# Turning one sample's cached keys beside the first pair of the prompt attention, with the order of two page requests swapped

## The chip, the cores and the metric

The kernel runs on one core of one Trainium2 chip. The metric is the time of one execution on the device in microseconds (us); the median of several executions is taken. A core has five engines that run programs of their own and meet at semaphores: TensorE (PE, with its weight loads as PEld), VectorE (DVE), ScalarE (ACT), GpSimd (POOL) and SyncE (SP), which only issues transfers here.

## The reference

One inference step of a decoder trunk with two layers, for a prompt of 256 tokens and for eight samples with four new tokens each and 1024 tokens of paged cache. All of it is fp32. The change lies in the second layer, whose attention has three branches (compressed, selected and sliding-window keys) for 16 query heads on 4 key heads. Cut to what matters:

```python
x = x + even_layer_mixer(rms_norm(x))           # layer 0
x = x + swiglu(rms_norm(x))
proj = rms_norm(x) @ w_in                       # layer 1: q, six kinds of k and v, gates
k_cmp, v_cmp = compress_blocks(past + new keys and values)
s_c = q @ k_cmp;  o_c = softmax(s_c) @ v_cmp;   imp = p_c @ cover
s_s = q @ k_sel;  o_s = softmax(s_s) @ v_sel    # k_sel: blocks of 64 keys with the highest imp
s_w = q @ k_win;  o_w = softmax(s_w) @ v_win    # the last 512 keys
o = g[0] * o_c + g[1] * o_s + g[2] * o_w
x = x + o @ w_out
x = x + swiglu(rms_norm(x))
```

The prompt has no past; a sample's keys come from its eight pages of 128 tokens, named by a page table, and from its window state.

## The kernel before, in words

The engines' programs are written out by hand, one function for each engine, and meet at semaphores that only count up. TensorE multiplies, and turns tiles (a transposition is a matmul with the identity, line 512, in the helper `turn`). ScalarE and VectorE carry results from the eight PSUM banks `ps[0..7]` to SBUF.

**Transfers.** All weights and cached pages pass through a ring of three slots. The list `plan` is written out in the order in which the blocks are used; block number i takes slot i mod 3 and may be requested when block i - 3 is released, which each entry of `plan` states as a semaphore and a value. SyncE goes through the list in order, waits for the release and issues; `take` is the reader's side, which waits until a block has landed. For the second layer's cached keys `k1` and values `v1` of a sample the work is halved: SyncE issues pages 0 to 3 and the window state, five transfers; GpSimd issues pages 4 to 7, four transfers, in a loop of its own over the same list (line 2123), which stands in its program behind the stores of the new keys, the gates' way through DRAM (`gate_scratch`) and the spreading of the samples' queries into `qb1` (line 2113). `take` waits for both halves. In front of `k1` 0 and `k1` 1 in the list stand the last part of the input projection and the weights `w1` of the prompt's compression.

**Layer 1 on TensorE.** Input projection; compression of the prompt's keys (`compress_prompt`); the prompt attention (`prompt1`); then the samples. In `prompt1` the heads go in eight pairs: `scores(0)` first, then a loop of scores of the next pair, values of the pair before (`values`) and the turning of two heads' weights (`turn_w`). Scores go to banks 0 to 3, turned weights to 4 to 6, values to 7. VectorE adds the masks and takes the maxima (`first`), ScalarE takes the exponentials (`probs`, line 1313), VectorE scales by sum and gate (`second`, line 1878), TensorE turns, ScalarE copies the turned weights to `PTp` (`keep`, line 1109) and later the output (`keep_out`).

**The samples** are worked on in four groups of two. First come the scores on the compressed keys (`compressed_and_new(0)`). Then the keys of samples 0 and 1 are turned: `turn_k1` makes six turns for a sample, each of four transposes into bank 6 or 7, and ScalarE and VectorE (`keep_k1`, line 1892 on VectorE) bring each to `KT`. For an even sample the two share the copies, for an odd one ScalarE makes all six. `KT[:, 0]` shares its place in SBUF with `PTp`, `KT[:, 1]` doesn't. Then follows `importance(0)` (line 986), a product on the softmax of the compressed scores, which VectorE (`cmp_rows`, line 1904) and ScalarE (`exp_compressed`, line 1343) make; then group by group scores (`scores_k1`, line 978) with the turns of the next even sample between them, values of the group before (`values1`, line 1017), and the turns of the next odd sample. Behind the four groups come output projection and FFN.

Of the kernel before, what the change touches and what calls it, by code (L numbers as in the profile page):

```python
# [103 lines left out]
def trunk(nc, off, x_prompt, x_sample, cache_kv0, cache_kv1, state_win, page_table, w_in0, w_out0, w_in1, w_out1,  # L104
# [3 lines left out]
    with ctx:  # L108
# [152 lines left out]
        plan = []  # L261
# [73 lines left out]
                plan.append((("w1", 0), p_h, 1))  # L335
            plan.append((("in", 1, n), in_p[1], 3 * (i + 1)))
        plan.append((("w1", 1), p_h, 3))
        order = [("k1", 0), ("k1", 1)]
        for g in range(4):
            order += [("k1", 2 * g + 2)] if g < 3 else []  # L340
            order += [("v1", 2 * g - 2), ("v1", 2 * g - 1)] if g >= 1 else []
            order += [("k1", 2 * g + 3)] if g < 3 else []
        order += [("v1", 6), ("v1", 7)]
        for kind, b in order:
            plan.append(((kind, b),) + ((k_p[2], 6 * (b + 1)) if kind == "k1" else (v_c[1], 2 * (b // 2) + 2)))
        ffn_plan(1)

        place, landed, fill = {}, {}, [0] * SLOTS
# [65 lines left out]
        def kept_k1(eng, b, i):  # L414

            if b % 2 == 0 and i % 2 == 1:
                eng.wait_ge(k_d[2], 3 * (b // 2) + i // 2 + 1)
            else:
                eng.wait_ge(k_a[2], 9 * (b // 2) + (3 + i + 1 if b % 2 else i // 2 + 1))

# [87 lines left out]
        def _(pe):  # L508
# [378 lines left out]
            def prompt1():  # L887
                def scores(j):
                    if j >= 1:
                        pe.wait_ge(a_m[1], 4 * j - 1)  # L890
                    kv = j // 2
                    q = [qT[64 * e:64 * e + 64, j, :] for e in range(2)]
                    for br in range(2):
                        k = [kT[64 * e:64 * e + 64, 4 * br + kv, :] for e in range(2)]
                        for e in range(2):
                            mm(ps[2 * e + br][:, 0:P], q[e][:, 0:P], k[e][:, 0:P], start=True, stop=True)
                        for e in range(2):
                            mm(ps[2 * e + br][:, P:3 * P], q[e][:, P:2 * P], k[e][:, 0:2 * P], start=True, stop=True)
                    for t in range(2):
                        for e in range(2):  # L900
                            last = mm(ps[2 * e][:, 384 + t * NCP:384 + (t + 1) * NCP], q[e][:, t * P:(t + 1) * P],
                                      kcp[64 * e:64 * e + 64, kv, :], start=True, stop=True)
                            if t == 1:
                                last.then_inc(a_s[1], 1)

                def turn_w(h):
                    pe.wait_ge(a_w[1], h + 1)
                    if h >= 1:
                        pe.wait_ge(a_te[1], h)
                    W = R[:, h % 3, :]  # L910
                    for br in range(2):
                        for j in range(3):
                            turn(ps[4 + br][:, j * P:(j + 1) * P], W[:, br * 384 + j * P:br * 384 + (j + 1) * P])
                    for t in range(2):
                        last = turn(ps[6][0:NCP, t * P:(t + 1) * P], W[:, 768 + t * NCP:768 + (t + 1) * NCP])
                    last.then_inc(a_t[1], 1)

                def values(j):
                    pe.wait_ge(a_te[1], 2 * j + 2)
                    if j >= 1:  # L920
                        pe.wait_ge(a_oe[1], j)
                    kv = j // 2
                    o = [ps[7][64 * e:64 * e + 64, 0:TP] for e in range(2)]
                    X = [PTp[:, e, :] for e in range(2)]
                    for e in range(2):
                        mm(o[e], vcp[0:NCP, kv * HD:(kv + 1) * HD], X[e][0:NCP, 768:1024], start=True, stop=False)
                    for br in range(2):
                        v = NQ1 + (3 + 2 * br) * KVW + kv * HD
                        for e in range(2):
                            mm(o[e], proj[:, 0, v:v + HD], X[e][:, br * 384:br * 384 + 256], start=False, stop=False)  # L930
                        for e in range(2):
                            last = mm(o[e][:, P:2 * P], proj[:, 1, v:v + HD], X[e][:, br * 384 + 256:br * 384 + 384],
                                      start=False, stop=br == 1)
                            if br == 1:
                                last.then_inc(a_pv[1], 1)

                scores(0)
                for j in range(NH // 2 + 1):
                    if j + 1 < NH // 2:
                        scores(j + 1)  # L940
                    if j >= 1:
                        values(j - 1)
                    if j < NH // 2:
                        turn_w(2 * j)
                        turn_w(2 * j + 1)
# [15 lines left out]
            def turn_k1(src, b, i):  # L961

                if i >= 2:
                    kept_k1(pe, b, i - 2)
                elif b == 1 or (b >= 3 and b % 2 == 1):
                    kept_k1(pe, b - 1, i + 4)
                for r in range(4):
                    a = ((4 * (i % 2) + r) * KVW + (i // 2) * P) if i < 4 else (NPG + r) * KVW + (i - 4) * P
                    last = turn(ps[6 + i % 2][:, r * P:(r + 1) * P], src[:, a:a + P])
                last.then_inc(k_p[2], 1)  # L970
# [91 lines left out]
            pe.wait_ge(a_oe[1], 8)  # L1062
            pe.wait_ge(qb_d[1], 1)
            compressed_and_new(0)
            for b in range(2):
                src = take(pe, "k1", b)
                for i in range(6):
                    turn_k1(src, b, i)
            importance(0)
            for g in range(4):  # L1070
                if g < 3:
# [33 lines left out]
        def _(act):  # L1105
# [245 lines left out]

            def keep_k1(b):
                for i in range(0, 6, 2 - b % 2):
                    act.wait_ge(k_p[2], 6 * b + i + 1)
                    if b >= 2:
                        act.wait_ge(k_s[1], 12 * (b // 2 - 1) + 2 * i + 1 + b % 2)
                    copy(KT[:, b % 2, i, :], ps[6 + i % 2][:, :]).then_inc(k_a[2], 1)
# [47 lines left out]
            for k in range(2):  # L1405
                act.wait_ge(p_h, 2 * k + 1)
                copy(hid_rows[0:63, k, :], ps[PCMP_BANKS[k]][0:63, 0:CH]).then_inc(p_he, 1)
                if k == 0:
                    keep_qk(1, (8, 9, 10))
                act.wait_ge(p_h, 2 * k + 2)  # L1410
                for hf in range(2):
                    j = 2 * k + hf
                    last = f(hidp[:, j, 0:63], ps[7 - k][:, hf * 64:hf * 64 + 63], ACT.Silu, bias=cb[:, j:j + 1])
                last.then_inc(p_he, 1)
            prompt1()
            keep_k1(0)
            keep_k1(1)
            exp_compressed(0)
            for g in range(4):
                if g < 3:  # L1420
# [20 lines left out]
        def _(dve):  # L1441
# [444 lines left out]

            def keep_k1(b):
                for i in range(1, 6, 2):
                    dve.wait_ge(k_p[2], 6 * b + i + 1)
                    if b >= 2:  # L1890
                        dve.wait_ge(k_s[1], 12 * (b // 2 - 1) + 2 * i + 1)
                    v.tensor_copy(KT[:, 0, i, :], ps[7][:, :]).then_inc(k_d[2], 1)
# [270 lines left out]
```

## Time and profile before

| what | us |
|---|---|
| median of 3 runs | 1401.43 |
| lowest and highest | 1399.24, 1411.8 |
| the profiled execution, on the device | 1401.84 |
| its span in the profile | 1400.1 |

The busy shares over the span are TensorE 91%, VectorE 56%, ScalarE 24%, GpSimd 17%. The profile page has six parts: the engines' busy time; the span in 40 slices with the TensorE clock that was granted (1.00 is 2.4 GHz, 0.50 is 1.2 GHz) and the transfers; the queues; the chain of work that ended last, followed back from the end; the costliest groups of instructions by line and tile; and the transfers' issues. Rows of busy time by stretch give its start and end, its length, then for each engine its busy us with the count of instructions, then the granted clock and the transfers. Beside the page the trace can be asked for a timeline, for the busy time in given stretches, for waits and for the transfers issued in a stretch. In the second layer the input projection ends near 897, the prompt attention lies between 919.3 and 997.9, the samples' attention ends at 1123.9.

### The profile page before, as it was taken

The numbers are of one execution on the slowest core, as the hardware profiler recorded it, in microseconds if no ns is written. First come the engines' busy times: TensorE is split into PE (matmuls) and PEld (weight loads), VectorE is DVE, ScalarE is ACT, GpSimd is POOL, SyncE is SP. The second block draws the span as 40 slices with busy tenths as digits, with TensorE's granted clock in tenths as the row PEclk, the third lists the DMA queues.
The fourth block names the chain that finished last, engine by engine and source line by source line (L and its number), as shares of the span: only waits on it lengthen the run. The fifth ranks groups of instructions, "written<-read, shape, count | busy, mean of one in ns | idle before, by whom it ended". The sixth has DMA issues, their size and how long they took to land.

```text
span 1400.1 us, 26283 instructions
## 1 busy us (share of the span) xinstructions
PE 1277.7 (91%) x10100; PEld 1027.8 (73%) x10100; DVE 778.9 (56%) x1632; ACT 342.8 (24%) x897; POOL 243.5 (17%) x327
## 2 busy tenths in 40 slices
PE   7996898958998989999999999977788799999996
PEld 4453576737887789799999955655455478999996
DVE  2805545575567572476875448559343218767742
ACT  2124534423432221100000011359533211000000
POOL 1103000052422330111211111250113121121100
PEclk9998799979999999999999999979999899999999
DMA  8337697886637561354526433350246654543350
GB/s 303 128 118 276 191 344 273 274 278 229 194 132 246 195 230 43 120 172 130 181 85 205 162 121 121 114 140 1 74 149 214 213 180 141 161 156 127 125 166 34
DMA packets 150783, 236.12 MB, mean 169 GB/s; under 512 B 10594, under 2 KB 113250, under 8 KB 150242
## 3 DMA queue, kind: packets, MB, share of 16 engines
q1 hardware_dynamic: 138290, 201.91, 43.6%
q0 software_dynamic: 8208, 30.44, 6.5%
q10 hardware_dynamic: 4160, 2.10, 0.5%
q8 instruction: 80, 1.31, 0.4%
q14 instruction: 45, 0.37, 0.1%
HBM read 229.09 MB, written 13.64 MB: 173 GB/s over the span
## 4 chain that ended last, share of the span: by engine, by line
PE 80%; DVE 4%; DMA 4%; ACT 4%; SPq 3%; issue 3%; POOL 0%; POOLq 0%; DVEq 0%; ACTq 0%
PE ps L756 20%; PE ps L547 11%; PE ps L781 11%; PE ps L512 10%; PE ps L847 8%; PE ps L722 5%; PE ps L652 2%; PE ps L734 2%; DMA ring<-in_cache_kv 2%; SPq L394 2%; ACT big L1109 2%; PE ps L978 2%; SPq L504 2%; PE ps L553 1%; PE ps L704 1%
## 5 line engine op out<-in xcount | busy, mean ns | idle before, releaser
L512 PE MATMUL ps<-ct,ring 128*128 128x128 f32 x960 | 145.7, 291 | 30.6 <-issue 9.4
L847 PE MATMUL ps<-big,proj 128*128 128x168 f32 (+1 forms) x1024 | 164.4, 314 | 3.6 <-DVE big L1790 3.6
L512 PEld LDWEIGHTS ps<-ct,ring 128*128 128x128 f32 x960 | 112.5, 148 | 71.2 <-issue 46.4
L547 PE MATMUL ps<-ring,xT 128*128 128x512 f32 (+1 forms) x384 | 158.8, 569 | 0.6 <-DMA ring<-in_w_in 0.6
L847 PEld LDWEIGHTS ps<-big,proj 128*128 128x128 f32 x1024 | 152.7, 195 | 8.5 <-issue 8.0
L547 PEld LDWEIGHTS ps<-ring,xT 128*128 128x128 f32 x384 | 69.3, 190 | 77.8 <-issue 76.4
L756 PE MATMUL ps<-kT,proj 128*128 128x144 f32 x960 | 124.2, 286 | 0.0
L756 PEld LDWEIGHTS ps<-kT,proj 128*128 128x128 f32 x960 | 120.3, 190 | 0.0
L1109 ACT ACTIVATE big<-ps 128x512 f32<-128x512 f32 (+3 forms) x172 | 87.7, 533 | 108.9 <-PE ps L512 108.2
L2051 POOL TENSOR_TENSOR big<-rows 128x576 f32<-128x576 f32 x22 | 51.0, 2320 | 261.4 <-DVE rows L1686 228.0
L756 PE MATMUL ps<-xT,ring 128*128 128x144 f32 x640 | 85.0, 286 | 0.0
L2080 POOL DMA_DIRECT2D ring<-in_cache_kv x64 | 34.7, 544 | 278.8 <-PE ps L704 155.7
L756 PEld LDWEIGHTS ps<-xT,ring 128*128 128x128 f32 x640 | 81.3, 190 | 0.2
L1271 ACT ACTIVATE rows<-rows 128x576 f32<-128x576 f32 x22 | 15.1, 685 | 266.0 <-DVE rows L1686 255.2
L1568 DVE COPY big<-ps 128x512 f32<-128x512 f32 x64 | 44.0, 691 | 56.7 <-PE ps L512 56.7
L1787 DVE TENSOR_TENSOR big<-kT 128x672 f32<-128x672 f32 x32 | 57.5, 1804 | 17.9 <-PE ps L847 17.6
L512 PE MATMUL ps<-ct,rows 128*128 128x128 f32 (+2 forms) x272 | 45.5, 307 | 22.0 <-DVE rows L1878 9.5
L722 PE MATMUL ps<-xT,ring 128*128 128x288 f32 x256 | 64.5, 414 | 0.9 <-ACT xT L1109 0.9
L722 PEld LDWEIGHTS ps<-xT,ring 128*128 128x128 f32 x256 | 49.5, 194 | 14.9 <-ACT xT L1109 1.1
L2123 POOL DMA_DIRECT2D ring<-in_cache_kv x64 | 34.4, 538 | 144.2 <-issue 80.6
L512 PEld LDWEIGHTS ps<-ct,rows 128*128 128x128 f32 (+2 forms) x272 | 31.3, 146 | 34.6 <-DVE rows L1878 11.1
L2038 POOL TENSOR_TENSOR big<-pq 128x672 f32<-128x672 f32 x32 | 48.8, 1551 | 37.8 <-ACT pq L1109 27.6
(296 smaller groups left out, 2095.8 us busy)
## 6 DMA issues: line engine op xcount, KB each, us to landing
ring<-in_cache_kv SPq DMA_DIRECT2D x128, 512.0 KB, 5.8
ring<-in_w_gu SPq DMA_DIRECT2D x44, 1024.0 KB, 7.7
ring<-in_w_in SPq DMA_DIRECT2D x11, 2048.0 KB, 7.9
ring<-in_w_down SPq DMA_DIRECT2D x16, 1408.0 KB, 6.5
ring<-in_cache_kv SPq DMA_DIRECT2D x128, 128.0 KB, 3.2
ring<-in_cache_kv POOLq DMA_DIRECT2D x128, 128.0 KB, 3.5
ring<-in_w_out SPq DMA_DIRECT2D x4, 2048.0 KB, 9.8
ring<-in_state_win SPq DMA_DIRECT2D x16, 512.0 KB, 5.5
```

What stands on the lines that cost most here:

```text
L512: return nc.tensor.transpose(out, in_, C("ident", 0, rows, rows))
L547: last = mm(ps[b + t][:, 0:w], xT[:, k, t * P:(t + 1) * P], src[:, k, :], start=k == 0, stop=k == KD - 1)
L722: last = mm(ps[4 + j][:, 0:T], src[:, k, j * P:(j + 1) * P], oT[:, k, :], start=k == 0, stop=k == KD - 1)
L756: last = mm(out[x], lhs[x][:, k, y, :], rhs[x][:, k, :], start=k == 0, stop=k == 3)
L781: last = mm(out[x], lhs[x][:, k, :], rhs[x][:, k, :], start=k == 0, stop=k == HK - 1)
L847: last = mm(cmp_out(u, si, n), w1s(s, o)[:, hf * P:(hf + 1) * P], XS[(4 * kp + si) % XB][:, o, 0:n], start=o == 0, stop=o == 7)
L1109: return f(out, in_, ACT.Copy)
L1568: v.tensor_copy(KT[:, cc % 2, p, :], ps[5 + i % 3][:, :]).then_inc(k_d[0], 1)
L1787: last = tt(X[:, :, 0:84].rearrange("p o (h m) -> p h o m", h=NKV), a, b, op)
L2038: nc.gpsimd.tensor_tensor(XS[(4 * kp + si) % XB][:, :, 84:168].rearrange("p o (h m) -> p h o m", h=NKV), a, b, op).then_inc(c_g, 1)
L2051: nc.gpsimd.tensor_tensor(big[:, 2 * T * n:2 * T * (n + 1)], R[:, 1, 0:2 * T], R[:, 2, 0:2 * T], ALU.mult).then_inc(u_e[l], 1)
L2080: pool.dma_start(dst, c[page(pool, b, pg), :, part, :].rearrange("g s n -> (g s) n")).then_inc(s_half[i % SLOTS], 16)
```

## The change

The keys of sample 1 are turned on TensorE directly behind the first pair's scores of the prompt attention, in place of behind the attention and sample 0. Their six copies stand on ScalarE ahead of the prompt's exponentials. TensorE waits for the last of these copies before it goes on, since banks 6 and 7 are needed. In `plan` the block of sample 1 comes before that of sample 0, and the release values are adapted: the first six turns now release sample 1's block, the next six sample 0's. Sample 0 stays where it was. Counts of semaphores are adapted on all sides.

```diff
-        order = [("k1", 0), ("k1", 1)]
+        order = [("k1", 1), ("k1", 0)]
...
-            plan.append(((kind, b),) + ((k_p[2], 6 * (b + 1)) if kind == "k1" else (v_c[1], 2 * (b // 2) + 2)))
+            plan.append(((kind, b),) + ((k_p[2], 6 * (b + 1 if b >= 2 else 2 - b)) if kind == "k1" else (v_c[1], 2 * (b // 2) + 2)))
...
             if b % 2 == 0 and i % 2 == 1:
                 eng.wait_ge(k_d[2], 3 * (b // 2) + i // 2 + 1)
+            elif b < 2:
+                eng.wait_ge(k_a[2], i + 1 if b else 6 + i // 2 + 1)
             else:
...
                 scores(0)
+                src = take(pe, "k1", 1)
+                for i in range(6):
+                    turn_k1(src, 1, i)
+                kept_k1(pe, 1, 5)
                 for j in range(NH // 2 + 1):
...
-                elif b == 1 or (b >= 3 and b % 2 == 1):
+                elif b == 0:
+                    kept_k1(pe, 1, i + 4)
+                elif b >= 3 and b % 2 == 1:
                     kept_k1(pe, b - 1, i + 4)
...
             compressed_and_new(0)
-            for b in range(2):
-                src = take(pe, "k1", b)
-                for i in range(6):
-                    turn_k1(src, b, i)
+            src = take(pe, "k1", 0)
+            for i in range(6):
+                turn_k1(src, 0, i)
             importance(0)
...
-                    act.wait_ge(k_p[2], 6 * b + i + 1)
+                    act.wait_ge(k_p[2], (6 * b if b >= 2 else 6 - 6 * b) + i + 1)
...
+            keep_k1(1)
             prompt1()
             keep_k1(0)
-            keep_k1(1)
             exp_compressed(0)
...
-                    dve.wait_ge(k_p[2], 6 * b + i + 1)
+                    dve.wait_ge(k_p[2], (6 * b if b >= 2 else 6 - 6 * b) + i + 1)
```

## Rows read from the trace of the kernel before

**Rows 1.** The page's chain that ended last, its share of the span by engine.

```profile
PE 80%; DVE 4%; DMA 4%; ACT 4%; SPq 3%; issue 3%; POOL 0%; POOLq 0%; DVEq 0%; ACTq 0%
```

**Rows 2.** By stretch: length, busy PE, PEld, DVE, ACT, POOL, clock, DMA share, GB/s.

```profile
919.30:997.90 78.60, 57.49 (x480) 42.29 (x480) 60.35 (x198) 57.36 (x248) 12.00 (x32) 0.87 0.15 44
997.90:1009.30 11.40, 9.18 (x76) 6.64 (x76) 3.04 (x9) 5.70 (x12) 2.27 (x5) 1.00 0.26 79
```

**Rows 3.** Timeline, start of the prompt attention: start, us, engine, instructions, idle before.

```profile
922.05 0.79 PE L901 MATMUL ps<-kcp,qT 64*128 64x15 f32 x8
925.44 0.40 ACT L1313 ACTIVATE rows<-rows,st 128x128 f32<-128x128 f32 x1 [6.98 <-DVE st L1869]
928.35 1.13 DVE L1878 TENSOR_TENSOR rows<-rows,st 128x256 f32<-128x256 f32 x3
929.76 1.10 PE L512 MATMUL ps<-ct,rows 128*128 128x128 f32 x8
929.87 0.56 DVE L1862 TENSOR_TENSOR rows<-ps,ct 128x384 f32<-128x384 f32 x1 [0.39 <-PE ps L901]
```

**Rows 4.** Timeline of the queues that request the first block of keys.

```profile
913.01 0.44 SPq L504 DMA_DIRECT2D ring<-in_state_win  x1
...
924.26 3.96 POOL L2113 COPY pq<-qT 64x32 f32<-64x32 f32 x16
928.22 0.54 POOL L2123 DMA_DIRECT2D ring<-in_cache_kv  x1
...
931.73 0.54 POOL L2123 DMA_DIRECT2D ring<-in_cache_kv  x1 [0.62 <-issue]
```

**Rows 5.** Transfers issued near 913.0 and 931.7: size, us from issue to landing.

```profile
ring<-in_state_win SPq DMA_DIRECT2D x1, 512.0 KB, 6.2
...
ring<-in_cache_kv POOLq DMA_DIRECT2D x1, 128.0 KB, 2.4
```

**Rows 6.** Busy time of a stretch in the attention's start, columns as in rows 2.

```profile
935.00:940.00 5.00, 5.00 (x32) 3.70 (x30) 3.14 (x11) 3.46 (x15) 2.29 (x5) 0.50 0.35 109
```

**Rows 7.** The chain that ended last, in time: turns of weights, values.

```profile
933.84 1.97 PE ps L512 x8
...
939.34 1.05 PE ps L926 x4
...
943.14 1.04 PE ps L512 x8
...
964.07 0.65 PE ps L926 x4
...
966.17 1.04 PE ps L512 x8
```

**Rows 8.** Timeline behind the prompt attention: turns, copies, softmax of compressed scores, importance.

```profile
1000.62 6.83 PE L512 MATMUL ps<-ct,ring 128*128 128x128 f32 x40 [0.25 <-ACT big L1109]
...
1003.36 0.69 DVE L1892 COPY big<-ps 128x512 f32<-128x512 f32 x1 [0.75 <-PE ps L512]
...
1004.07 4.02 ACT L1109 ACTIVATE big<-ps 128x512 f32<-128x512 f32 x6 [0.81 <-PE ps L512]
...
1004.23 0.15 DVE L1904 TENSOR_SCALAR st<-st 128x1 f32<-128x1 f32 x1
...
1007.98 0.31 ACT L1343 ACTIVATE rows<-ps,st 128x63 f32<-128x63 f32 x1
...
1008.92 0.43 PE L986 MATMUL ps<-rows,ct 128*128 128x64 f32 x2 [1.47 <-DVE rows L1907]
```

**Rows 9.** Timeline of ScalarE ahead of the prompt attention: copies and table loads.

```profile
907.73 5.14 ACT L1109 ACTIVATE kT<-ps 64x512 f32<-64x512 f32 x9 [0.21 <-PE ps L512]
912.88 1.28 ACT L1413 ACT_TABLE_LOAD   x1
...
917.17 1.28 ACT L1313 ACT_TABLE_LOAD   x1
```

**Rows 10.** The waits between 890 and 1130: us in total, times, longest.

```profile
PE ps L1017 <- DMA ring<-in_state_win: 6.1, 1, 6.1
```

## The prediction

> **What bounds the kernel now.** I read the page first, then the chain of work that ended last around the prompt attention of the second layer, then its timeline engine by engine, then the transfers that its moved part needs.
>
> The chain is TensorE's for four fifths of the span [rows 1], but a change is worth what its own stage makes of it, and here two stages are touched. In the prompt attention (919.30 to 997.90) TensorE is busy 57.49 us of 78.60 and VectorE 60.35 [rows 2]: no engine is full, the stage is a ring of dependences between the four of them, and a late start of that ring is paid in full at its end. In the stretch behind it (997.90 to 1009.30), where both samples' keys are turned today, TensorE is busy 9.18 us of 11.40 [rows 2]: here twelve turns stand on the path, six of them the ones that move.
>
> The start of the prompt attention is the place to look at closely [rows 3]. TensorE ends the first pair's scores at 922.84. VectorE then prepares heads 0 and 1, ScalarE takes the first exponential at 925.44, VectorE's last product for head 0 runs from 928.35 to 929.48, TensorE turns its weights at 929.76. TensorE has a hole after 922.84, and the change puts six turns into it. The question is whether their data are there.
>
> They are not. A block of cached keys comes in two halves, and `take` waits for both. SyncE's half is requested first: its last transfer is issued at 913.01 and takes 6.2 us [rows 4, 5], so it is there at 919.2. GpSimd's half stands behind that engine's stores, the gates' round trip and sixteen copies that end at 928.22 [rows 4]. Only then are its four pages issued, the first at 928.22, the fourth at 931.73, which lands 2.4 us after its issue [rows 4, 5]: 934.13. Today nobody notices, as the keys are taken after 999. GpSimd's program is not changed, and its order of requests already puts the first block's pages first. "Requested first" therefore gives block 1 these times and block 0 the next four; it doesn't bring any request forward.
>
> **The change part by part.**
>
> *The new wait.* TensorE stands from 922.84 to 934.13, 11.3 us. Queued behind `take` on TensorE are all later scores, turns and values of the prompt attention. ScalarE has the six copies of `keep_k1(1)` ahead of its first exponential, so it stands too, and VectorE, with heads 0 and 1 prepared, waits for that exponential.
>
> *The six turns.* Each is four transposes and one 128x512 copy on ScalarE. The granted clock while TensorE works from 935 to 940 is 0.50, the lower level (1.2 GHz), after a hole in its work [rows 6]; behind the prompt attention it is 1.00 (2.4 GHz) [rows 2]. At the lower level eight transposes take 1.97 us [rows 7], so six turns take 3 x 1.97 = 5.9. At the higher, ten turns with their copies take 6.83 us [rows 8], so six take 4.1. ScalarE's copies come every 4.02 / 6 = 0.67 us [rows 8], and one of them follows the last turn. From pages to last copy: 5.9 + 0.67 = 6.6 us, or 4.1 + 0.67 = 4.8. I take 6.6, since TensorE will have done nothing for 11 us, as before the row at 0.50. The last copy ends at 934.13 + 6.6 = 940.7.
>
> *The exponential's table.* ScalarE reloads its function table directly ahead of the first use: copies end at 912.87, the load for the next function starts at 912.88 and takes 1.28 us [rows 9]. The load for the prompt's exponentials, 1.28 us at 917.17 [rows 9], is hidden today, as ScalarE waits until 925.44 anyway. Behind six copies it comes after them and before the exponential, in the open: 1.28 us (0 if it is still placed before the copies). The first exponential starts at 940.7 + 1.3 = 942.0 instead of 925.44: +16.6 us; with the higher clock and a hidden load it would be +13.5. The Trainium skill ("ScalarE: Activation LUTs", What ACT_TABLE_LOAD costs) adds a drain to each such switch and gives about 2.66 us in all. By it this delay would be 18.0 and the net sum 14.1 rather than 12.7; the row shows 1.28 with no gap ahead of it, and I go by the row.
>
> *Given back in the ring.* VectorE waits 0.39 us for the second pair's scores before head 2 [rows 3]. After the change these follow the turns directly while ScalarE still loads its table, so that wait goes: -0.4. The rest of the ring has the same instructions in the same order and moves as a whole.
>
> *Given back behind the prompt.* The last six turns there are gone. What then holds the importance product is not the turns but the softmax of the compressed scores: VectorE's last copy (1003.36) and its own maximum (ends 1004.38) don't move, as they follow block 0's turns; ScalarE's exponential stands today at 1007.98 only because six copies from 1004.07 stand before it [rows 8]. It can start at 1004.38, so the importance product (1008.92) and all scores behind it come 1007.98 - 1004.38 = 3.6 us earlier at most. I take 3.5. Bounds: 0 if something else holds that product, 4.1 if all six turns count.
>
> *Queues.* Block 3's slot is now free once block 1 is turned, so its nine transfers (five on SyncE, four on GpSimd) are issued in the prompt attention, behind those of the first three blocks. They delay nothing there, and nobody waits for block 3 later, so this is worth 0. The long waits for transfers in the decode part, 6.1 us the worst [rows 10], are for blocks whose request follows another block's release, and move along with it. The swapped order costs nothing: both blocks are requested back to back.
>
> *Sum.* 16.6 - 0.4 - 3.5 = +12.7 us. The profiled execution (span 1400.1) took 1401.84, so 1414.5; it lies 0.4 above the median of the runs shown, 1401.43, against which I predict 1414.1. That is 0.9% slower; a measurement of this kernel can tell about 1% (14.0 us) from no change.
>
> **The rivals.**
>
> *The clock comes back in the start-up.* Today TensorE's work from 933.84 to 943.14 is at the lower level: a turn of weights in 1.97, scores, values in 943.14 - 939.34 = 3.80 [rows 7]. At the higher level the turn takes 1.04 and the values 966.17 - 964.07 = 2.10 [rows 7], the scores between them (about 3.5) about half. That is 0.9 + 1.7 + 1.7 = 4.3 us. If the six turns bring the clock up and it holds, the net is 12.7 - 4.3 = +8.4, 1409.8. The Trainium skill ("TensorE: Matmul & The Clock Gate", What's actually happening) says so much: the engine is throttled by default and sustained activity releases it. Against its holding: between the weights of head 0, done at 930.86, and those of head 1 at 933.84 TensorE idles 3 us [rows 3, 7], which the change leaves as it is, and behind this hole the clock is at 0.50 today. Chance 0.14.
>
> *No wait (the other side).* If GpSimd's pages were there when the scores end, at 922.84, the turns and the load would put the first exponential at 922.84 + 6.6 + 1.3 = 930.7, +5.3 us, net 5.3 - 0.4 - 3.5 = +1.4: 1402.8, no slower that could be told. It decides at a landing 11.3 us earlier than today's. The issue times speak against it. Chance 0.04.
>
> *The table switch costs its drain too.* Net +14.1, 1415.5. Chance 0.08, for the rows show no such gap.
>
> *Nothing comes back behind the prompt.* If VectorE's chain or a lower clock in the shorter stretch holds the importance product, the 3.5 us stay: net +16.2, 1417.6. Against it: VectorE's maximum is ready at 1004.38 and waits for ScalarE [rows 8]. Chance 0.10.
>
> **How the numbers follow.** Forecast 0.60, with a range of its own from 1411 to 1417: the turns at either clock, the load hidden or not, and the clock in the stretches behind, which can differ by a microsecond or two either way. The four rivals take 0.36. The last 0.04 I can't tie to one mechanism: 0.03 of it is on the faster side, 0.01 no change. Slower by over 1% means above 1415.4: 0.18 of the forecast, 0.04 of the drain, 0.10 of the fourth rival: 0.32. Faster by over 1%: 0.03. Between: 0.65. The range, 1405 to 1419, holds the forecast and the rivals but for the second, with some 3 us about each.
>
> **What would show it.** TensorE idle from the first pair's scores until four GpSimd page transfers have landed, with their issue times as today. Six turns at about 0.98 us each. An activation table load between ScalarE's sixth copy and the first exponential. The prompt attention's end about 16 us later than today, the importance product 3.5 us closer to it. SyncE issuing block 3's pages in the prompt attention. I am wrong if GpSimd's first page goes out much before 928, if the first exponential starts well before 940, or if the prompt attention ends less than 12 us later.

## The result, and the profile after

The changed kernel took 1419.23 us (median of 4 runs) beside 1400.83 us for the kernel before (median of 4): a ratio of 1.0111, with a 95% interval from 1.0082 to 1.0139. Run once more, unchanged, it took 1417.16 us beside 1403.63: 1.0107, from 1.0066 to 1.0149. The ratios and intervals here and below are estimates of their own and not the quotients of the two medians beside them, from which they differ by up to 0.2%. The prediction was 1414.1 us, a ratio of 1.009, which lies in both intervals: the forecast's size is right.

The profiled execution's span is 1417.0 us. The chain that ended last, its share by engine, answers to [rows 1]:

```profile
PE 78%; DVE 5%; DMA 4%; ACT 4%; issue 3%; SPq 3%; POOL 2%; POOLq 0%; DVEq 0%; ACTq 0%
```

GpSimd has gone from 0% to 2%. Its work is not longer (busy 242.9 us, 243.5 before); it now stands on the chain. The timeline shows where (start, us, engine, line, instructions, idle time before and what ended it):

```profile
923.86 0.49 PE L898 MATMUL ps<-kT,qT 64*128 64x128 f32 x4 [1.05 <-DVE vcp L1845]
...
925.27 0.52 PE L903 MATMUL ps<-kcp,qT 64*128 64x15 f32 x8
...
929.23 3.91 POOL L2120 COPY pq<-qT 64x32 f32<-64x32 f32 x16
...
936.66 0.54 POOL L2130 DMA_DIRECT2D ring<-in_cache_kv  x1 [0.62 <-issue]
...
939.11 5.28 PE L514 MATMUL ps<-ct,ring 128*128 128x128 f32 x24 [13.32 <-DMA ring<-in_cache_kv]
...
943.83 1.19 ACT L1116 ACTIVATE big<-ps 128x512 f32<-128x512 f32 x2 [0.35 <-PE ps L514]
...
945.04 1.28 ACT L1320 ACT_TABLE_LOAD   x1
...
945.07 0.49 PE L898 MATMUL ps<-kT,qT 64*128 64x128 f32 x4 [0.69 <-ACT big L1116]
945.13 3.61 SPq L506 DMA_DIRECT2D ring<-in_cache_kv  x4
...
946.33 0.40 ACT L1320 ACTIVATE rows<-rows,st 128x128 f32<-128x128 f32 x1
...
947.12 0.54 POOL L2130 DMA_DIRECT2D ring<-in_cache_kv  x1 [0.63 <-issue]
...
954.24 1.97 PE L514 MATMUL ps<-ct,rows 128*128 128x128 f32 x8 [2.18 <-DVE rows L1885]
...
957.58 0.41 PE L898 MATMUL ps<-kT,qT 64*128 64x128 f32 x4
...
960.74 1.09 PE L514 MATMUL ps<-ct,rows 128*128 128x128 f32 x8
...
1015.60 0.44 PE L960 MATMUL ps<-kc,pq 128*64 128x63 f32 x4 [0.51 <-ACT xT L1116]
...
1020.99 0.69 DVE L1899 COPY big<-ps 128x512 f32<-128x512 f32 x1 [0.75 <-PE ps L514]
...
1022.04 0.31 ACT L1350 ACTIVATE rows<-ps,st 128x63 f32<-128x63 f32 x1 [1.15 <-DVE st L1911]
...
1022.99 0.69 PE L994 MATMUL ps<-rows,ct 128*128 128x64 f32 x2 [2.04 <-DVE rows L1914]
```

Read it from the top as a relay. TensorE ends the first pair's scores at 925.79 and stands 13.32 us, released by a transfer. That transfer is the fourth of GpSimd's pages, issued at 936.66; the four stand behind the same sixteen copies as in [rows 4]. Six turns follow, ScalarE's last two copies end at 945.02, the table load begins at 945.04, and the first exponential at 946.33. All the while VectorE has heads 0 and 1 ready. Behind the prompt attention, which ends at 1015.60, the six remaining turns are followed by VectorE's last copy, its maximum, ScalarE's exponential at 1022.04 and the importance product at 1022.99.

The transfer behind that wait, in the view of transfers issued near 936.66 (size, us from issue to landing), beside [rows 5]:

```profile
ring<-in_cache_kv POOLq DMA_DIRECT2D x1, 128.0 KB, 2.3
```

It lands at 936.66 + 2.3 = 939.0, and the first turn starts at 939.11.

The executions differ ahead of the change, those of one program too: the output projection of layer 0 begins at 546.73 and 550.64 in two traces of before, at 553.36 and 547.05 in two of after, with the same program up to there. So the traces are compared from the start of the first pair's scores, which in the trace of before is this row:

```profile
919.33 0.80 PE L896 MATMUL ps<-kT,qT 64*128 64x128 f32 x4 [1.05 <-DVE vcp L1838]
```

In after it is the first row of the timeline above (923.86), in its second trace 917.56. The end of the span lies 480.82 us behind it in before and 493.18 in after: the changed stretch costs 12.4 us. In the second executions it is 480.29 and 494.17: 13.9 us. The prediction's sum was 12.7. The medians differ by 18.4 and 13.5 us. Of the 16.9 us between the first two spans, 4.5 lie ahead of the first pair's scores; what makes them was not tied to a cause, and stays open.

The following landmarks are taken from the timelines of all kernels run, in us from the start of the first pair's scores. "Prompt end" is the start of the samples' scores on the compressed keys, "importance" the start of that product for the first and second group.

| kernel | first exponential | prompt end | importance 0 | importance 1 | end |
|---|---|---|---|---|---|
| before | 6.11 | 78.64 | 89.59 | 113.25 | 480.82 |
| before_again | 6.06 | 78.49 | 89.43 | 113.08 | 480.29 |
| after | 22.47 | 91.74 | 99.13 | 125.82 | 493.18 |
| after_again | 22.41 | 93.57 | 102.87 | 125.70 | 494.17 |
| wait_only | 4.65 | 85.54 | 96.49 | 120.04 | 487.35 |
| order_only | 4.53 | 75.96 | 89.36 | 112.89 | 480.38 |
| pool_first | 9.18 | 78.36 | 85.76 | 108.58 | 477.07 |
| table_first | 20.99 | 92.47 | 102.03 | 128.83 | 497.33 |
| pool_table | 6.23 | 78.81 | 88.34 | 115.13 | 483.30 |
| pool_table_filled | 7.78 | 79.45 | 89.21 | 111.94 | 479.49 |
| filled_behind | 21.96 | 93.43 | 103.11 | 125.83 | 494.07 |
| before_filled_start | 6.06 | 76.36 | 89.25 | 112.08 | 477.63 |

### The profile page after: what moved, and what is told of

It reads as the page before. It is cut to its first block, busy times and chain, and to the rows that moved or that the text cites. A ratio compares the mean times of both kernels' runs of the same rounds, so it can differ in the third digit from the quotient of the medians.

```text
span 1417.0 us, 26284 instructions
## 1 busy us (share of the span) xinstructions
PE 1277.7 (90%) x10100; PEld 1027.5 (73%) x10100; DVE 778.2 (55%) x1632; ACT 342.0 (24%) x897; POOL 242.9 (17%) x327
## 4 chain that ended last, share of the span: by engine, by line
PE 78%; DVE 5%; DMA 4%; ACT 4%; issue 3%; SPq 3%; POOL 2%; POOLq 0%; DVEq 0%; ACTq 0%
PE ps L758 19%; PE ps L549 11%; PE ps L783 11%; PE ps L514 11%; PE ps L849 8%; PE ps L724 5%; DMA ring<-in_cache_kv 3%; PE ps L654 2%; PE ps L736 2%; PE ps L986 2%; SPq L394 2%; ACT big L1116 2%; PE ps L706 1%; PE ps L555 1%; SPq L506 1%
## 5 line engine op out<-in xcount | busy, mean ns | idle before, releaser
L514 PE MATMUL ps<-ct,ring 128*128 128x128 f32 x960 | 150.0, 298 | 43.5 <-DMA ring<-in_cache_kv 22.4
L514 PEld LDWEIGHTS ps<-ct,ring 128*128 128x128 f32 x960 | 116.9, 152 | 84.7 <-issue 60.8
```

What stands on the lines that cost most here:

```text
L514: return nc.tensor.transpose(out, in_, C("ident", 0, rows, rows))
```

## The experiments

The theory: the price of the change is the wait for GpSimd's half of the block, with the turns and the table load behind it; without the wait the change is free. The rivals: the turns and the load cost as much wherever the pages are; the swapped order of requests costs something by itself; TensorE's clock, not the wait, sets what is paid.

**The kernels themselves, run again.** before_again is the kernel before, unchanged, as one more entry:

> The kernel before, unchanged, as a second execution. The profile of the changed kernel starts the first pair's scores 4.5 us later than the profile of before did, although nothing ahead of that is changed. Theory A (executions differ there by themselves, in the waits for pages of the first layer and in the granted clock): this execution too differs from the first one by some us at the first pair's scores, which started at 919.33. Theory B (the changed program shifts what lies ahead of it, by its other instruction layout): this one starts them within 1 us of 919.33, and every kernel made from the changed one near 923.9. The time lies within 0.5% of the kernel before under both.

It took 1402.25 us beside 1402.21 for the other runs of before on that chip, a ratio of 0.9983 (0.9960 to 1.0007), and its landmarks agree with the first trace to 0.6 us. That is how well a cost behind the first scores can be told from one trace, where the clock falls in the same places. The first pair's scores themselves began at 921.16, 1.8 us later than in the first trace. Two of its rows, busy TensorE by stretch (length, busy us, granted clock, share and GB/s of the transfers), serve as the measure for those below:

```profile
936.16:944.16 8.00, 8.00 (x47) 0.50 0.37 113
991.64:999.64 8.00, 5.00 (x42) 0.94 0.00 0
```

The lower level stands in the start-up of the prompt attention, 15 to 23 us behind the first scores, though TensorE is fully busy there. In the last 8 us ahead of the prompt's end the clock is nearly at the higher one. The changed kernel was run again too:

> The changed kernel, unchanged, as a second execution. Theory A (the change costs 12.4 us between the first pair's scores and the end, 493.2 us against 480.3 to 480.8 in two executions of the kernel before; the rest of what was timed lies ahead of it and varies by itself): the same stretch again 491 to 496 us, and the time 10 to 16 us above the kernel before. Theory B (the changed program is also later ahead of the change): the first pair's scores start again near 923 to 924, above the two executions of the kernel before (919.3 and 921.2).

The result is above: 1.0107, and the stretch behind the first scores, 494.17 us, is as expected. The first pair's scores began at 917.56, earlier than in either trace of before: what differs ahead of the change varies by itself, as the first theory in both expectations has it. Its rows show what differs between two executions of one program, in three stretches: the 8 us ahead of the prompt's end, from there to the importance product, and the 6 us behind:

```profile
1003.14:1011.14 8.00, 4.99 (x30) 0.69 0.00 0
1011.14:1020.43 9.29, 7.12 (x48) 0.72 0.03 9
1020.43:1026.43 6.00, 6.00 (x30) 1.00 0.70 241
```

In the first trace of after the same three stretches read:

```profile
1007.60:1015.60 8.00, 5.00 (x40) 0.92 0.00 0
1015.60:1022.99 7.39, 4.98 (x49) 0.97 0.03 10
1022.99:1028.99 6.00, 6.00 (x17) 0.50 0.74 234
```

The time at the lower level lies behind the importance product in the one and ahead of it in the other, and importance 1 starts at 125.82 and 125.70. A microsecond gained or lost in one of these stretches is no verdict until the next one has been read.

**wait_only** is the kernel before with TensorE's wait for the first block behind the first scores, and no turn moved:

```diff
                 scores(0)
+                take(pe, "k1", 0)
                 for j in range(NH // 2 + 1):
```

> The kernel before, with nothing moved, but TensorE waits behind the first pair's scores until the first block of keys (sample 0 here) has landed, without turning it. Theory A: the second pair's scores start when the fourth GpSimd page has landed, 14.8 us after the first pair's scores start instead of 7.2, and the whole prompt attention ends 7 to 8 us later: about +7.5 us in the time. Rival (the start-up of the ring has slack): within 2 us of the kernel before.

1412.57 us beside 1402.21: 1.0078 (1.0057 to 1.0099). Timeline:

```profile
934.85 0.54 POOL L2124 DMA_DIRECT2D ring<-in_cache_kv  x1 [0.62 <-issue]
...
937.19 0.80 PE L896 MATMUL ps<-kT,qT 64*128 64x128 f32 x4 [12.53 <-DMA ring<-in_cache_kv]
```

The exponentials of the first pair aren't held up (4.65 us behind the first scores), but the second pair's scores stand 12.53 us until the page requested at 934.85 has landed. They start 14.45 us behind the first scores instead of 7.10, the prompt's end moves by 6.9 to 7.1 us, and the end by 6.5 to 7.1. Expected was 7.5. So the wait alone is about half of the 12.4 to 13.9 us by which the changed stretch grows. That the ring gives nothing back is not what the trace shows: head 0's weights are turned 7.5 us late (17.98 instead of 10.44), head 2's only 5.5 (29.23 instead of 23.75), and most of what came back is lost again ahead of the prompt's end, where the clock is at 0.75 in the last 8 us instead of 0.94. The times give the wait more, some 11 us (8.0 to 13.9 by the interval); what they have beyond the traced stretch stays open.

**pool_first** is the changed kernel with GpSimd's four pages of sample 1 requested ahead of the gates' way back from DRAM:

```diff
+            for i, (name, _, _) in enumerate(ringed):
+                if name == ("k1", 1):
+                    half_block(i, name)
             pool.wait_ge(g_s, 1)
...
-                if name[0] not in ("k1", "v1"):
+                if name[0] not in ("k1", "v1") or name == ("k1", 1):
                     continue
```

(`half_block` holds the lines that stood in the loop.)

> The changed kernel, but GpSimd issues its four pages of sample 1 ahead of the gates' round trip, some 18 us earlier, so that they land before the first pair's scores end. Theory A (the wait for GpSimd's half is the loss): TensorE has no hole of 13 us before the six turns, the first exponential comes about 11 us after the start of the first pair's scores (6.1 in the kernel before, 22.5 in the changed one), and the time is 11 to 12 us below the changed kernel, 0 to 4 us above the kernel before. Rival (the six copies and turns ahead of the exponentials are the loss, whenever the pages land): the time stays 10 us or more above the kernel before.

1402.18 us beside 1402.21: 1.0002 (0.9978 to 1.0026). Timeline:

```profile
917.97 0.54 POOL L2111 DMA_DIRECT2D ring<-in_cache_kv  x1 [0.62 <-issue]
...
924.57 0.74 PE L903 MATMUL ps<-kcp,qT 64*128 64x15 f32 x8
...
925.25 1.09 PE L514 MATMUL ps<-ct,ring 128*128 128x128 f32 x8
...
929.74 1.28 ACT L1320 ACT_TABLE_LOAD   x1
...
931.03 0.40 ACT L1320 ACTIVATE rows<-rows,st 128x128 f32<-128x128 f32 x1
```

The fourth page goes out 3.88 us ahead of the first scores, where after issues it 12.80 us behind them, and the turns follow the scores with no idle time. They run at the higher level: from 925.25 to the last copy's end at 929.72 they take 4.5 us, at a granted clock of 1.00. The first exponential is 9.18 us behind the first scores where it was 22.47 (about 11 was expected). All four other parts of the change are still there, and the kernel is level with before: within that interval (some 3 us to either side) the requests' place on GpSimd carries the whole price. What the turns and the load still cost ahead of the exponentials, 9.18 - 6.11 = 3.1 us, the shorter stretch behind the prompt gives back: the importance product comes 7.39 us behind the prompt's end instead of 10.95. The trace shows its end even 3.75 us closer to the first scores than in before; the times don't show that gain.

**order_only** swaps the two blocks and their turns and leaves all twelve behind the prompt attention (against the kernel before; the release values are those of the change):

```diff
-        order = [("k1", 0), ("k1", 1)]
+        order = [("k1", 1), ("k1", 0)]
...
-            for b in range(2):
+            for b in (1, 0):
                 src = take(pe, "k1", b)
```

> The changed order of the two blocks, requests and turns (sample 1 first, then sample 0), but both turned behind the prompt attention as in the kernel before. Theory A (the order costs nothing, only the move does): first exponential 6.1 us behind the start of the first pair's scores, the stretch from there to the end within 2 us of 480.5, the time within 4 us of the kernel before. Rival (the order of requests or copies costs by itself): 3 us or more above.

1403.82 us beside 1403.63: 1.0003 (0.9978 to 1.0028), as expected. Its trace shows more than that, in the two stretches of before_again and in the one from the prompt's end to the importance product, and then at that product:

```profile
937.97:945.97 8.00, 6.70 (x64) 0.92 0.33 110
990.93:998.93 8.00, 4.99 (x29) 0.68 0.00 0
998.93:1012.33 13.40, 10.47 (x72) 0.81 0.22 73
...
1012.33 0.43 PE L990 MATMUL ps<-rows,ct 128*128 128x64 f32 x2 [2.04 <-DVE rows L1911]
```

The first exponential, at 4.53 where 6.1 was expected, is early by the first scores, which ran at the higher level (1.93 us). The start-up has the instructions of before, yet the clock is at 0.92, and the turn of head 2's weights comes 19.30 us behind the first scores instead of 23.75. Then the clock is low at the prompt's end, where it was 0.94, and the importance product, now behind sample 0's turns, comes 13.40 us behind the prompt instead of 10.95. It starts at 89.36 where before has 89.59: of 4.4 us 0.2 are left. Not all of this is the clock's: with sample 0 last, VectorE's last copy and its maximum follow all twelve turns, and TensorE waits 2.04 us ahead of the product where it waits 1.47 in [rows 8]. Estimated from these two waits the order costs some 0.6 us there; no run has the order alone at an equal clock.

**table_first** puts one exponential of one column on ScalarE ahead of the six copies; nothing reads its result:

```diff
                 last.then_inc(p_he, 1)
+            f(st[:, 94:95], C("ident", 0, 1), ACT.Exp)
             keep_k1(1)
```

> The changed kernel, with a one-column exponential on ScalarE ahead of the six copies, so that the function table is loaded while ScalarE waits for the turns. Theory A (the table load stands in the open in the changed kernel): the first exponential of the prompt starts right behind the sixth copy, 1.28 us closer to it, and the prompt attention is about 1.3 us shorter than in the changed kernel. Rival (something else holds the first exponential, or a drain comes with the switch): no change, or 2.6 us.

One execution was timed, at 1422.02 us, which alone tells nothing of a microsecond. Timeline:

```profile
920.88 1.28 ACT L1422 ACT_TABLE_LOAD   x1
...
943.04 1.09 ACT L1116 ACTIVATE big<-ps 128x512 f32<-128x512 f32 x2 [0.26 <-PE ps L514]
...
944.03 0.39 ACT L1320 ACTIVATE rows<-rows,st 128x128 f32<-128x128 f32 x1
```

The load now stands at 920.88, ahead of the first scores, and the exponential follows the copy directly, 20.99 us behind the first scores instead of 22.47: 1.5 us. So 1.28 us of load was in the open, as the prediction had it; the last 0.2 us aren't the load's. The gain isn't seen behind it: the prompt's end, 92.47, lies between the two of after, and the end is at 497.33, with a granted clock of 0.71 ahead of the prompt's end, 0.68 up to the importance product and 0.50 behind it, low in all three stretches.

**filled_behind** puts eleven products of the identity with itself between sample 0's turns and the importance product; nothing reads them. It asks whether the low clock behind the importance product in the first trace of after comes from the idle time ahead of it:

```diff
                 turn_k1(src, 0, i)
+            for i in range(11):
+                mm(ps[0][:, 0:P], C("ident"), C("ident"), start=True, stop=True)
             importance(0)
```

> The changed kernel, with eleven products of the identity with itself on TensorE between sample 0's last turn and the importance product, where it idles 2 us; nothing reads them. Theory A (in the changed kernel the granted clock falls behind this hole, and the first scores of the group take 1.91 us a pair of products instead of 1.01, which gives back 2.9 of the 3.6 us that the move saves there): the scores run at 1.01 us, and importance product to the first group's softmax is 2 to 3 us shorter than in the changed kernel. Rival (the clock falls for another reason): no change, or up to 1 us longer where the products delay the importance product.

1417.88 us beside 1403.63: 1.0090 (1.0061 to 1.0119), no gain over after_again's 1.0107 that could be told. In this execution the clock had fallen ahead of the prompt's end (0.70) and was at 1.00 behind the importance product, as in after_again, which has no filling. Inconclusive: where the low stretch falls changes without the edit, so this pair can't tell what the edit does. Importance 1 starts at 125.83, as in both traces of after.

**before_filled_start** is the kernel before with sixteen such products between the turned weights of head 0 and those of head 1; nothing reads them:

```diff
+                        for i in range(16 if j == 0 else 0):
+                            mm(ps[7][:, 384:512], C("ident"), C("ident"), start=True, stop=True)
```

> The kernel before, with sixteen products of the identity with itself into bank 7 on TensorE between the turned weights of head 0 and those of head 1 of the prompt attention; nothing reads them. TensorE stands 3 us there, from 930.86 to 933.84 in the kernel before, and works at a granted clock of 0.50 behind it until 943. Theory (the hole lowers the clock, filling it keeps it up): the clock from 935 to 940 is near 1.00, values of the first pair end 2 to 4 us earlier, and the samples' work ends 2 to 4 us earlier than the 480.3 to 480.8 us of before, ratio 0.997 to 0.999. Rival (the clock falls somewhere else in the prompt attention, as in order_only): the start is 2 to 4 us earlier, the granted clock in the last 8 us ahead of the prompt's end falls from 0.94 to about 0.7, and the end is at 480 to 481 us, ratio 0.999 to 1.001. Third case (the products themselves run slowly and delay head 1's turn): start as before or up to 1 us later, ratio 1.000 to 1.002.

1400.17 us beside 1403.29: 0.9996 (0.9971 to 1.0020). In time:

```profile
932.72 1.09 PE L512 MATMUL ps<-ct,rows 128*128 128x128 f32 x8
933.65 3.74 PE L946 MATMUL ps<-ct 128*128 128x128 f32 x32
937.23 1.04 PE L512 MATMUL ps<-ct,rows 128*128 128x128 f32 x8
```

and by stretch:

```profile
937.37:945.37 8.00, 6.71 (x69) 1.00 0.33 108
990.73:998.73 8.00, 4.99 (x30) 0.69 0.00 0
998.73:1011.62 12.89, 10.92 (x72) 0.79 0.21 66
```

The hole is filled, head 1's turn takes 1.04 us where it took 1.97 [rows 7], and head 2's turn comes 4.0 us sooner. In the eleven other traces, where TensorE idles ahead of it, head 1's turn takes 1.93 to 1.97 us: for the work right behind the hole the filling makes the difference, as far as one trace can show it. For the stretch that follows it isn't shown to be the cause, since order_only reached 0.92 there with the hole left open. The Trainium skill ("TensorE: Matmul & The Clock Gate", What's actually happening) says that the engine is throttled by default and sustained activity releases it. The start-up agrees: 1.00 with the hole filled, 0.50 in before. The prompt's end is 2.3 us sooner and the importance product 0.3: the rival on record, the low clock at the end of the prompt attention instead. The end lies at 477.63, 2.7 us sooner than in before_again, as the theory had it; the times don't show it.

**pool_table** joins pool_first and table_first; **pool_table_filled** adds the products of filled_behind.

> The changed kernel with two mendings together and nothing else: GpSimd's four pages of sample 1 are requested ahead of the gates' round trip, and a one-column exponential on ScalarE ahead of the six copies loads the table early. pool_first brought the end of the samples' work 3.5 us ahead of the kernel before (477.1 against 480.3 to 480.8 us, counted from the first pair's scores), table_first put the first exponential 1.5 us earlier. Theory (the wait and the open table load are the whole price, the clock behind is not moved by them): first exponential at 7.7 to 7.9 us instead of 9.18, end 475 to 477 us, 4 to 6 us ahead of the kernel before, ratio 0.996 to 0.998. Rival (what the start gains goes into a stretch at the lower clock at the end of the prompt attention, as in order_only): the prompt attention ends after 79 us, with a granted clock near 0.7 in the 8 us ahead of its end, and the end is at 479 to 481 us, ratio 0.998 to 1.002.

1405.96 us beside 1403.29: 1.0000 (0.9971 to 1.0030). The first exponential comes 6.23 us behind the first scores, as late as in before (6.11) with six turns ahead of it; 1.6 us of that are the first scores, at the higher level in this execution (1.93 us instead of 3.51). The stretches as for after_again:

```profile
999.29:1007.29 8.00, 5.81 (x28) 0.50 0.00 0
1007.29:1016.83 9.54, 7.23 (x49) 0.68 0.03 8
1016.83:1022.83 6.00, 6.00 (x17) 0.50 0.72 238
```

The clock is low in all three, the prompt attention ends no sooner than in before, and the end is at 483.30, where the theory had 475 to 477. That is the rival on record, and worse than its numbers. But the traced execution took 1413.47 us and is one of the two slowest of the twelve, so its end isn't that of the median.

> The changed kernel with three causes taken away at once: GpSimd's pages of sample 1 requested ahead of the gates' round trip, the exponential's table loaded ahead of the six copies, and the hole ahead of the importance product filled. Theory A: first exponential about 8 us behind the start of the first pair's scores, the stretch from there to the end 474 to 477 us against 480.5 in the kernel before and 477.1 with the pages alone: 3 to 6 us below the kernel before, if nothing varies ahead of it. Rival (the six copies cost more on ScalarE than the six turns save behind): at or above the kernel before.

1401.92 us beside 1403.63: 0.9987 (0.9959 to 1.0015). First exponential at 7.78, as expected; the end, 479.49, is later than the 474 to 477 expected. No version is faster than the kernel before beyond its own interval.

## Why the prediction was right, and where it was not

**The wait: right, and sized by its end.** Idle time was forecast at 11.3 us and is 13.3. Most of the difference is on the other side: the first pair's scores took 1.93 us instead of 3.51 as the clock was at the higher level, so TensorE began to wait sooner. In the second trace of after they took 3.49, and the wait is 11.5. What counts is when the last page lands, 15.1 us behind the first scores against 14.8 in before [rows 4, 5]; the forecast used that time, so the longer wait added only 0.3. wait_only and pool_first show that it is the cause.

**The six turns: 6.6 forecast, 5.9 found.** From 939.11 to the last copy's end at 945.02. The first four ran near the lower level's rate, one copy each 0.86 to 0.94 us; the last two copies run without a gap, 1.19 us together, and the scores behind them are at the higher level (0.49 us for four, against 0.80 in wait_only). The clock rose during the turns. Where TensorE had not stood before them (pool_first) they took 4.5 us, so the rival without a wait, priced at +5.3 us to the first exponential with turns at the lower level, came out at +3.1.

**The table load: right.** 1.28 us directly behind the sixth copy, in the open. First exponential: 22.47 - 6.11 = 16.4 us late, forecast 16.6. The copy ends at 945.02, the load starts at 945.04 and the exponential follows it at 946.33. The Trainium skill ("ScalarE: Activation LUTs", What ACT_TABLE_LOAD costs) adds a drain to each such switch. It doesn't show in these rows.

**VectorE's wait ahead of head 2: right, 0.5 us for 0.4.** VectorE no longer stands there. Head 0's weights are turned 26.56 - 10.44 = 16.1 us late, head 1's 30.38 - 14.51 = 15.9: 0.5 less than the first exponential, 0.2 of it by head 0's turn already.

**The ring in the start-up: the step that failed.** It was to move as a whole, with the clock's return as a rival of 4.3 us and a chance of 0.14. It did come back, in part: by head 2's turn the delay is 36.88 - 23.75 = 13.1 us, 2.7 less (13.3 in the second executions). That turn is at 960.74 in after, and in before it is

```profile
943.07 1.09 PE L512 MATMUL ps<-ct,rows 128*128 128x128 f32 x8
```

The forecast argued that the hole between head 0's and head 1's weights would lower the clock. Head 1's turn did run at the lower level (1.97 us at 954.24), but by 957.58 four scores take 0.41 us again. So the prompt's end came 13.1 us later (15.1 in the second executions, where the clock was low ahead of it), not about 16.

**Given back behind the prompt: 3.5 forecast, 3.6 found in after.** The importance product starts 1022.99 - 1015.60 = 7.39 us behind the prompt's end instead of 10.95, and it is VectorE's last copy and maximum that hold it, as in [rows 8]. In after_again, with the clock at 0.72, it is 9.29, and only 1.7 us come back.

**A term that the sum didn't have.** Behind the importance product the first scores on cached keys run at the lower level (0.50 over 6 us, where before has 1.00). The chain that ended last in after, in time:

```profile
1022.99 0.69 PE ps L994 x2
1023.68 1.91 PE ps L986 x4
1025.58 1.05 PE ps L514 x4
1026.63 1.91 PE ps L986 x4
1028.54 0.98 PE ps L514 x4
1029.51 1.01 PE ps L986 x4
1030.52 0.59 PE ps L514 x4
```

Four scores take 1.91 us, then 1.01; four transposes 1.05 and 0.98, then 0.59. Over these rows that is 2 x 0.90 + 0.46 + 0.39 = 2.65 us, and 0.26 more for the importance product (0.69 against 0.43 in [rows 8]): 2.9 us, about what the start-up had given back.

In all, by the landmarks, 16.4 - 0.5 - 2.7 - 3.6 + 3.0 = 12.6 us at importance 1 and 12.4 at the end, the forecast being 16.6 - 0.4 - 3.5 = 12.7. So the sum was right to 0.3 us with two terms of the clock missing, -2.7 and +3.0, that cancelled. That is partly luck. In order_only, before_filled_start, pool_table and table_first a gain in the start-up is followed by low clock later, and how much is lost again differs (nearly all in order_only, all and more in pool_table); in pool_first it isn't followed by any (0.93 ahead of the prompt's end, 1.00 behind it). The second execution of the same program has 13.9 us. What sets the place of the low stretch stays open.

**No-cost items: right.** SyncE issues block 3's pages at 945.13 and GpSimd from 947.12, inside the prompt attention, and nobody waits for them. The swapped order is worth nothing that the times could tell (order_only).

**The chances.** 0.65 on "within 1%" and 0.32 on "slower by over 1%" came from a line at 1% that the forecast, +0.9%, nearly touched. The measured 1.1% lies just across it and has an interval from 0.8 to 1.4%: it can't tell the two apart. The first median, 1419.23, is 0.2 us above the range's end; the second, 1417.16, lies in it. The range was to leave some 3 us about each rival, but its upper end leaves 1.4 above the fourth rival's 1417.6.

## What to carry to other kernels

Before work is moved into a hole of one engine, find out when its data land there, and look at every queue that brings a part of them: here one half of a block was ready at 919 and the other at 934, and the wait cost 7 us of the traced stretch by itself, while requesting that half ahead of an unrelated round trip on the same queue brought the same change level with the kernel before. Count a function-table load as exposed where copies are put between its trigger and its first use. A few microseconds gained in a stretch that runs at the lower clock shouldn't be booked until the stretches behind it have been read.

## What the runs showed of the hardware

The granted clock fell in different places in executions of one program (0.92, 0.97, 0.50 and 0.69, 0.72, 1.00 in the same three stretches of after and after_again), at nearly the same cost to where the next group starts, 125.82 and 125.70 us. The Trainium skill ("TensorE: Matmul & The Clock Gate", What's actually happening) says that the place of the transition varies from run to run of a kernel; that agrees. And a busy engine isn't by itself one at the higher level: in before_again TensorE was busy 8.00 of 8 us at 0.50, in before_filled_start 6.71 of 8 us at 1.00 in nearly the same place. It got through more there, 69 instructions instead of 47, so a high busy share is no sign of speed.
